# Sampled sparse attention: the keys' norms one half ahead, with five key slots

### What is the reference?

```python
def rms_norm(x, g):
    xf = x.astype(jnp.float32)
    y = xf * lax.rsqrt(jnp.mean(xf * xf, axis=-1, keepdims=True) + EPS)
    return (y * g.astype(jnp.float32)).astype(x.dtype)

# in nsa_attention, for the sampled sequences
ps = jnp.pad(jnp.sum(p_c, axis=2), ((0, 0), (0, 0), (0, 0), (0, nsel * SEL_RATIO - nc)))
ps = ps.reshape(b, g, l, nsel, SEL_RATIO).sum(-1)      # block scores; the top 16 are selected
...
ks = jnp.pad(rms_norm(rows[:, :, 2], g_k[1]), ((0, 0), (0, pad), (0, 0), (0, 0)))
vs = jnp.pad(rows[:, :, 3], ((0, 0), (0, pad), (0, 0), (0, 0)))
...
    s = (jnp.einsum('bqghd,bgqkd->bghqk', qb, kg).astype(jnp.float32) * scale
         + group_bias(table, t5_bucket(dist)))
    p = masked_softmax(s, valid[:, :, None])
    return jnp.einsum('bghqk,bgqkd->bqghd', p.astype(vg.dtype), vg)
...
kw = rms_norm(win_k, g_k[2])                           # window branch, the same steps
...
o = gt[:, :, 0] * o_cmp + gt[:, :, 1] * o_sel + gt[:, :, 2] * o_win
```

### What does the change do?

In tick k, ScalarE now does `square(k+1)`, `copy_keys(k)`, `root(k+1)`, and VectorE `sum_squares(k+1)`, on even k the taking of scores, `invert(k+1)`. Of the key slots, those outside the weights' ring are three instead of two (the ring keeps two), so `keys_values` has 13 slots instead of 12. `pair_score` has no memory of its own any more and lies in `o`.

```diff
--- before.py
+++ after.py
@@ -1592,7 +1592,7 @@
 
         in_ring = g.ring[:].rearrange("p b k n -> p (b k n)").rearrange("p (s q n) -> p s q n", q=CHUNK_PAGES,
                                                                          n=GROUPS * HD)
-        rest = sb("keys_values", [P, 12, CHUNK_PAGES, GROUPS * HD])
+        rest = sb("keys_values", [P, 13, CHUNK_PAGES, GROUPS * HD])
         V_SLOTS = 16
         ring_turns = (0, 3, 5, 8, 11, 13)
         slots, used = [], [0, 0]
@@ -1600,10 +1600,11 @@
             v = n % V_SLOTS
             at_ring = v in ring_turns
             region = in_ring if at_ring else rest
-            key_slot = used[at_ring] % 2
+            key_slots = 2 if at_ring else 3
+            key_slot = used[at_ring] % key_slots
             used[at_ring] += 1
             before = ring_turns if at_ring else [x for x in range(V_SLOTS) if x not in ring_turns]
-            slots.append((region, at_ring, key_slot, 2 + list(before).index(v)))
+            slots.append((region, at_ring, key_slot, key_slots + list(before).index(v)))
         keys = [region[:, k] for region, _, k, _ in slots]
         values = [region[:, v] for region, _, _, v in slots]
 
@@ -1623,7 +1624,6 @@
         win_bias = sb("win_bias", [P, WINDOW])
         near_bias = sb("near_bias", [P, PAIRS, P])
         block_score = sb("block_score", [P, PAIRS, SEL_BLOCKS])
-        pair_score = sb("pair_score", [P, PAIRS, 2 * CMP_BLOCKS // 2])
         unselected = sb("unselected", [P, PAIRS, SEL_BLOCKS])
         sel_bias = sb("sel_bias", [P, PAIRS, SEL_BLOCKS])
         top = sb("top", [P, TOP_ROUNDS, 8])
@@ -1635,6 +1635,7 @@
         sums = sb("sums", [P, 2, 2])
         coef = sb("coef", [P, 2, 2])
         o = sb("o", [P, 2, HD])
+        pair_score = o[:].rearrange("p a d -> p (a d)").rearrange("p (t n) -> p t n", t=PAIRS)
         k_ps = ps("k_ps", [P, GROUPS, 512])
         s_ps = ps("s_ps", [P, 2, 512])
         t_ps = ps("t_ps", [P, 2, 512])
@@ -1863,11 +1864,11 @@
                 for k in ticks():
                     yield k
                     if in_range(k + 1):
-                        root(k + 1)
+                        square(k + 1)
                     if in_range(k):
                         copy_keys(k)
-                    if in_range(k + 2):
-                        square(k + 2)
+                    if in_range(k + 1):
+                        root(k + 1)
 
             def copy_set(t, i):
                 at = t * SETS + i
@@ -1939,7 +1940,7 @@
                 dve.wait_ge(group_summed, 1)
                 linked(nc.vector.tensor_tensor(s_cmp[:], s_cmp[:], g.gates_sampled[:, :, 0:1].to_broadcast(
                     [P, PAIRS, P]), ALU.mult))
-                nc.vector.tensor_reduce(pair_score[:], small_ps[:].rearrange("p (t n c) -> p t n c", t=PAIRS, c=2),
+                nc.vector.tensor_reduce(pair_score, small_ps[:].rearrange("p (t n c) -> p t n c", t=PAIRS, c=2),
                                         AX_X, ALU.add).then_inc(cmp_scaled, 1)
                 dve.wait_ge(cmp_scaled, 1)
                 half = SEL_BLOCKS - 1
@@ -2007,11 +2008,11 @@
                 for k in ticks():
                     yield k
                     if in_range(k + 1):
-                        invert(k + 1)
+                        sum_squares(k + 1)
                     if k % 2 == 0 and in_range(k - 1):
                         take_scores((k - 2) // 2)
-                    if in_range(k + 2):
-                        sum_squares(k + 2)
+                    if in_range(k + 1):
+                        invert(k + 1)
 
             def tails():
                 for t in range(PAIRS):
```

### What does the profiler show before the change?

How to read it: one execution, slowest core, us unless ns; L and a number is a source line. 1 busy time by engine, 2 the same in 40 slices (tenths; PEclk the granted TensorE clock), 3 DMA queues, 4 the chain that set the end, 5 groups by cost and what they waited for, 6 DMA issues and landing times. The chain is left out here.

```text
span 3806.7 us, 57145 instructions
## 1 busy us (share of the span) xinstructions
PE 3392.8 (89%) x23817; PEld 3088.4 (81%) x23817; DVE 1639.3 (43%) x1879; ACT 1274.9 (33%) x1363; POOL 208.7 (5%) x131
## 2 busy tenths in 40 slices
PE   7799999676577999999999999889759999999999
PEld 5699999354244999999999999863239999999999
DVE  4543334444544354333443354344544543334433
ACT  3432323123455243333333333230143433333322
POOL 0000000002231000000000000043010000000000
PEclk9899999656787999999999999957779999999999
DMA  4545352302554545454544444203245454445454
GB/s 143 185 159 173 117 158 92 117 1 89 166 188 142 164 149 164 146 166 155 166 154 164 160 155 165 85 1 112 100 144 166 144 165 150 165 160 164 148 166 136
DMA packets 317204, 537.06 MB, mean 141 GB/s; under 512 B 18213, under 2 KB 115455, under 8 KB 316040
## 3 DMA queue, kind: packets, MB, share of 16 engines
q1 hardware_dynamic: 316376, 529.70, 42.3%
q10 hardware_dynamic: 624, 4.46, 0.3%
HBM read 517.23 MB, written 25.19 MB: 142 GB/s over the span
## 5 line engine op out<-in xcount | busy, mean ns | idle before, releaser
L468 DVE TENSOR_TENSOR project_weights_low<-ring,project_weights_high 128x2048 fp32r<-128x2048 f32 x344 | 788.5, 2292 | 1203.0 <-ACT project_weights_high L403 1203.0
L403 ACT ACTIVATE project_weights_high<-ring 128x2048 fp32r<-128x2048 f32 x344 | 658.6, 1915 | 1264.3 <-PE project_banks L333 1264.2
L331 PE MATMUL project_banks<-high,project_weights_high 128*128 128x288 f32 x2560 | 763.3, 298 | 44.9 <-DVE project_weights_low L458 41.0
L332 PE MATMUL project_banks<-low,project_weights_high 128*128 128x288 f32 x2560 | 761.4, 297 | 0.0
L333 PE MATMUL project_banks<-high,project_weights_low 128*128 128x288 f32 x2560 | 761.2, 297 | 0.0
L331 PE MATMUL project_banks<-up_high,project_weights_high 128*128 128x288 f32 x2048 | 609.8, 298 | 27.5 <-DVE project_weights_low L458 27.5
L332 PE MATMUL project_banks<-up_low,project_weights_high 128*128 128x288 f32 x2048 | 608.7, 297 | 0.0
L333 PE MATMUL project_banks<-up_high,project_weights_low 128*128 128x288 f32 x2048 | 608.5, 297 | 0.0
L331 PEld LDWEIGHTS project_banks<-high,project_weights_high 128*128 128x128 f32 x2560 | 488.1, 191 | 47.3 <-DVE project_weights_low L458 42.6
L332 PEld LDWEIGHTS project_banks<-low,project_weights_high 128*128 128x128 f32 x2560 | 487.8, 191 | 0.0
L333 PEld LDWEIGHTS project_banks<-high,project_weights_low 128*128 128x128 f32 x2560 | 486.6, 190 | 0.0
(11 more groups left out here) (422 smaller groups left out, 3347.2 us busy)
## 6 DMA issues: line engine op xcount, KB each, us to landing
ring<-in_w_up_dram SPq DMA_DIRECT2D x128, 1024.0 KB, 5.2
ring<-in_w_down_dram SPq DMA_DIRECT2D x128, 1024.0 KB, 5.1
ring<-in_gla_w_in_dram SPq DMA_DIRECT2D x40, 1024.0 KB, 5.0
h<-in_cache_nsa_kv_dram SPq DMA_DIRECT2D x256, 128.0 KB, 2.2
ring<-in_w_out_dram SPq DMA_DIRECT2D x32, 1024.0 KB, 5.1
ring<-in_nsa_w_in_dram SPq DMA_DIRECT2D x28, 1024.0 KB, 5.0
sp_keys_values<-in_cache_nsa_kv_dram SPq DMA_DIRECT2D x80, 256.0 KB, 3.5
ring<-in_w_mem_kv_dram SPq DMA_DIRECT2D x16, 1024.0 KB, 5.8
```

What stands on the lines that cost most here:

```text
L331: nc.tensor.matmul(bank, w_high, moving_high[:, kt], start=(kt == 0), stop=False)
L332: nc.tensor.matmul(bank, w_high, moving_low[:, kt], start=False, stop=False)
L403: nc.scalar.activation(weights_high[:, c % 2], g.ring[:, c % RING], ACT.Copy).then_inc(rounded, 1)
L468: nc.vector.tensor_tensor(weights_low[:, c % 2], g.ring[:, c % RING], weights_high[:, c % 2].bitcast(F32), ALU.subtract).then_inc(split, 1)
```

### What were the times without the change?

| what | us |
|---|---|
| median of three runs (lowest to highest) | 3810.02 (3807.48 to 3811.71) |
| the profiled execution, its own time | 3808.96 |
| its span | 3806.7 |
| first scaling of keys on GpSimd (L1715) starts | 978.60 |
| last scaling of keys on GpSimd starts | 1193.13 |
| GpSimd idle before L1715, until `invert` (L1976) | 100.1 + 67.9 = 168.0 |
| longest two of these waits, both in the front | 27.5 and 12.6 |
| ScalarE idle before L1843, until the mean (L1972) | 61.9 |
| ScalarE idle before `square` (L1838), until a load | 4.5 + 3.2 + 3.0 + 1.9 = 12.6 |

### What happened to the run time?

The kernel now needs 0.78% more time.

The changed kernel takes 3838.38 us (median of four runs, 3836.55 to 3840.91) beside 3810.86 us for the kernel before (four runs, 3807.48 to 3814.05). That is 27.5 us more, 1.0072 by the medians; the ratio on record is 1.0078 with a 95% interval of 1.0065 to 1.0091. So it is slower, clear of the noise, though by less than one per cent. The profiled execution took 3836.55 us with a span of 3834.2 us, 27.5 us over the span before.

What follows compares the result with a forecast made beforehand. A loop of small steps, 40 times, was taken to pace the sparse stage. Twenty pairs lose 23 us, front and softmaxes 4; copies return perhaps 6, load waits 3: about 18 slower, 3828 us, range 3812 to 3842.

Steps and rivals of the forecast that it cites:

- the chain gets longer, not shorter: Sampled sparse stage: scaling, turning, copies, root and inverse come into line, a pair of halves costing 10.3 us instead of 9.14.
- the ping-pong: Sampled sparse stage before the change: ScalarE and VectorE hand root, key copies, square, sum and mean to and fro.
- the term for turning and scores: In the even half's chain: score matmuls start 2.97 us after scaling starts and take 1.05; turning taken as 1.09.
- a half without scores: Scaling, turning, copies, root and inverse in line in the sparse stage: 4.4 us by estimate instead of 3.84.
- one with scores: Even halves, where the inverse also stands behind the taking of scores: about 5.9 us instead of 5.30.
- the sum of 18: Whole kernel about 18 us slower, after chain, front and softmax losses and gains from probability copies and key-load waits.
- mostly idle: TensorE in the sampled sparse stage, said to stand beside a loop of small steps that paces the stage.
- The split between the two moves: Per half: root behind copies takes 3.84 us to 4.4; inverse behind scores takes 5.30 to about 5.9; a pair 1.15 more.
- The softmaxes: VectorE's long front block and the four softmaxes lose some 4 us more, since only one half is ready ahead.
- copies of the probabilities: In the sparse stage these copies slip under the chain, bringing back perhaps 6 us.
- waits for key loads: Of ScalarE's 12.6 us of waiting for key loads perhaps 3 come back, the rest lying in the front.
- The strongest counter-case: Load waits and probability copies both vanish, some 25 to 30 us, chain costs 20 or less: near 3802 us; faster 0.10.

### Why was the prediction right in direction, and 10 us short?

**The main cause.** The change made the kernel 27.5 us slower (3838.38 beside 3810.86 us) because VectorE's inverse for the next half's norm now stands behind the taking of scores. The scores wait for scaling, turning and score matmuls, so these come into one chain with the norm, where before they ran beside it. With that one move put back, everything else of the change in place, the kernel took 3808.58 us, the same as before (ratio 1.0003, 0.9993 to 1.0012); with that move and without ScalarE's, it took 3826.43 us. With both moves put back, and the slots and the single half ahead kept, it took 3806.93 us. So ScalarE's move of the root behind the key copies costs 1.7 us alone, about the size of the noise, and another 12 us (3838.38 less 3826.43; the two come from different sets of runs) where VectorE's is made too: the period without scores is 2.48 us without ScalarE's move and 5.05 with it, as the second half of a pair can then no longer follow at once.

**The forecast that the chain gets longer, not shorter: right.** The prediction followed the dependences through GpSimd and TensorE instead of counting the ping-pong that the change removes. In the trace ScalarE's wait for the mean fell from 61.9 to 5.9 us, and its wait for turned keys rose from 21.8 to 109.3.

**The size of a step: right at TensorE's full clock; the term for turning and scores was too small.** The prediction put a half without scores at 4.4 us and one with scores at 5.9, a pair at 10.3. Where the granted clock is high, the changed kernel has 4.38 and 5.92. But the terms for turning and for the score matmuls were taken from the row of a stretch at full clock (1.09 and 1.05 us). Over the clean stretches of the changed kernel (those that meet neither the front nor a softmax) the granted clock is 0.72, between the two levels of 1.2 and 2.4 GHz, and where it is low turning takes 1.97 and scores 1.92 us, and pairs took 10.98 and 12.78 us instead of 10.3. The trace before had such rows too (1.97 and 1.92 us, granted clock 0.63 in a stretch), only that they cost nothing there: two pairs took 18.53 us at 0.63 and 18.30 at 0.87.

With extra transposes in TensorE's waits, whose results nothing reads, the granted clock of these stretches rose to 1.00, two pairs went from 23.77 to 20.67 us and the changed kernel from 3838.38 to 3826.85 us. So the low clock of the waiting TensorE is worth 9 to 12 us of the 27.5: 11.5 between these two medians, which come from different sets of runs, and 8.9 when each is taken against the kernel before in its own set. The 18.6 us that are left (3826.85 less 3808.22) meet the sum of 18, which counted a full clock, partly by chance: the sum charged twenty pairs with 23 us and took 9 back, while in the profile of the kernel with the extra transposes the clean steps, about half of all, are 13.5 us longer than before, the steps across the softmaxes 3.4 longer and those behind them 1.4 shorter. The same transposes in the kernel before left its total where it was (0.9994, 0.9984 to 1.0003).

The prediction had also called TensorE mostly idle; before the change it was busy for 148.6 of the stage's 226 us, and cost nothing because it stood beside the loop. The Trainium skill, on the page "TensorE: Matmul & The Clock Gate", Part 1, says that TensorE's clock is gated to half when it has idled and released by activity; the rows agree, with 1.97 us for turning in the waiting TensorE and 1.09 at a granted clock of 1.00.

**The split between the two moves: not right.** The prediction charged about half of a pair's loss to the root behind the copies and half to the inverse behind the scores, as terms that add. They don't add: beside the kernel before, ScalarE's move alone cost 0.0 us (3808.58 beside 3808.55), VectorE's alone 17.9 (3826.43), both 27.5; beside the kernel with both orders old the first two are 1.7 and 19.5. A chain of 4.38 us a half without scores in it is no longer than the old loop's mean of 4.58 (9.16 for a pair).

**The softmaxes: about right.** The prediction had 4 us more for the front and the softmaxes together; the three steps across a softmax took 10.12 us instead of 8.99, 3.4 in all, and the front cost nothing (its two steps took 18.01 us instead of 18.38). The reason given, that only one half is ready ahead, was a small part of it: with one half ahead and both orders old such a step took 9.24 us. A small step of VectorE was also held up by GpSimd there (below); what else makes up the 1.13 us is not shown.

**What was to come back: the load waits did, the copies are not shown.** The prediction had 6 us for copies of the probabilities that slip under the chain, and 3 of the 12.6 us of waits for key loads, the rest lying in the front. The waits for loads fell to 4.7 us; in the kernel before only 4.8 of the 12.6 lay in the front. The slots alone do that: with them and both old orders the waits fell to 5.1 us, and the kernel took 3804.62 us beside 3808.55 (ratio 0.9988, 0.9976 to 0.9999). The fifteen scalings that follow the softmaxes, five behind each, where the probabilities are copied, are 0.7 us shorter in the changed kernel (82.1 beside 82.7 us in all), but with the slots alone they took 75.7, so a gain from the copies cannot be read from them. The strongest counter-case, in which both gains exceed the chain's cost and the kernel ends near 3802 us, needed a chain that costs 20 us or less; the clean steps alone grew by 26.8.

### What carries over to other kernels?

When a step is moved in an engine's program, write down the whole cycle of dependences that it then belongs to, through all engines; a step of 0.2 us that is put behind a wait brings everything into its loop that this wait hangs on. Price TensorE's pieces in such a chain at the duration that they have at half clock too: here a TensorE that worked in short pieces with waits between them was granted 0.72 over a stretch, and the trace before already had rows at both levels, where they cost nothing. And two moves that each close a cycle are worth testing one by one: here one of them alone cost about as much as the noise.

### What did the runs show that was not expected?

Work that nobody needs made the changed kernel faster by 9 to 12 us: TensorE's waits filled with 8 or 16 transposes raised the granted clock from 0.72 to 1.00.

Small steps of VectorE can be held up by GpSimd. Groups by line and shape, in the stage (line, engine, operation, count, total us, mean ns, idle before), of the kernel before:

```profile
L1972 DVE TENSOR_SCALAR sp_ss<-sp_ss 128x8 f32<-128x8 f32 x40 | 7.7, 194 | 1.4
L1994 DVE COPY sp_s<-sp_s_new 128x32 f32<-128x32 f32 x4 | 4.1, 1024 | 4.2 <-PE sp_s_ps L1768 4.2
L2022 DVE TENSOR_SCALAR sp_neg_max<-sp_neg_max 128x2 f32<-128x2 f32 x4 | 0.7, 169 | 0.1
```

and of the changed kernel:

```profile
L1973 DVE TENSOR_SCALAR sp_ss<-sp_ss 128x8 f32<-128x8 f32 x40 | 16.2, 406 | 1.4
L1995 DVE COPY sp_s<-sp_s_new 128x32 f32<-128x32 f32 x4 | 0.7, 181 | 13.2 <-PE sp_s_ps L1769 13.2
L2023 DVE TENSOR_SCALAR sp_neg_max<-sp_neg_max 128x2 f32<-128x2 f32 x4 | 5.8, 1453 | 0.1
```

The same instructions take 0.17 us or up to 1.88, by whether a scaling on GpSimd runs at the time. In the timeline of the changed kernel:

```profile
1114.38 1.90 POOL L1716 TENSOR_TENSOR sp_keys_values<-sp_keys_values,sp_ss 128x1024 f32<-128x1024 f32 x1 [3.16 <-DVE sp_ss L1977]
1114.42 1.88 DVE L2023 TENSOR_SCALAR sp_neg_max<-sp_neg_max 128x2 f32<-128x2 f32 x1
```

The step of 1.88 us ended at 1116.30, and the scaling at 1116.28. In the changed kernel the copy is free of this and the mean and the softmax's maximum are not; the softmax's exponential then waited 0.97 us longer than its table load, beside 0.52 before. Not every step is held up: the sum of the squares at 1098.18 us lay beside a scaling and took 1.17 us, no more than its usual 1.22. The Trainium skill, on the page "SBUF — State Buffer", section "SBUF: two separate sides", says that VectorE, in some of its operations, and GpSimd share a pair of ports that the one that starts first holds for its whole instruction; the rows agree, with an end at 1116.30 us, 0.02 behind GpSimd's.
